# Row norms applied to the products, square sums as a tree on GpSimd, and another order of products, in a decoder layer on one core

### What is the reference?

```python
def rmsnorm(x, g):
    y = x * lax.rsqrt(jnp.mean(x * x, axis=-1, keepdims=True) + EPS)
    return y * g

def swiglu(x, wg, wu, wd):
    return (jax.nn.silu(x @ wg) * (x @ wu)) @ wd

def layer(h, p, prm, q_pos, attend, conv_hist):
    h = h + 0.5 * swiglu(rmsnorm(h, g_ff1), w1_gate, w1_up, w1_down)      # norm 0
    mix, ckv, kpe, conv_state = token_mix(rmsnorm(h, g_mix), ...)         # norm 1
    h = h + mix
    h = h + 0.5 * swiglu(rmsnorm(h, g_ff2), w2_gate, w2_up, w2_down)      # norm 2
    gate = jax.nn.sigmoid(rmsnorm(h, g_ple) @ w_pg + b_pg)                # norm 3
    return h + gate * (p @ w_pp), ...
# the final rmsnorm of h with g_final is norm 4
```

### What was edited?

- Norms 0, 2 and 3: `n_hi` and `n_lo` are made from h times gain alone (`raw_high`, `raw_low`, chunk by chunk), without the reciprocal root. It is applied on DVE to the gate and up products instead (to the gate product alone in the embedding gate), before silu or sigmoid, in every hidden step and every pair. `rstd` gets a copy for each row block. Norms 1 and 4 keep `norm_scale`.
- The 8 squares are added on POOL by a tree of three adds (`square_sum`) instead of DVE's reduce. The last row sum of all is made of four chunks added on POOL and four that PE sums directly.
- The first loads: gains first, x of r = 0 in two halves, weight slots between them.
- In the bodies but the last, PE makes hidden 5 before down 1, and down tiles in plain order. The row sums of norm 0 and 2 come after hidden steps, the one of r = 0 of norms 1 and 3 between gate and up of hidden 4.
- The final stores are issued by SP, the last block's in four parts.

The diff, cut to its core:

```diff
@@ sync
-        for r in range(NRB):
+        sp.dma_start(gain[:, :], gains).then_inc(gain_in, 16)
+        sp.dma_start(h[:, 0:KC // 2, rows(0)], xT[:, 0:KC // 2, rows(0)]).then_inc(x_half, 16)
+        sp.dma_start(raw[0][:, :], wstream[0]).then_inc(raw_in[0], 16)
+        sp.dma_start(h[:, KC // 2:KC, rows(0)], xT[:, KC // 2:KC, rows(0)]).then_inc(x_in[0], 16)
+        sp.dma_start(raw[1][:, :], wstream[1]).then_inc(raw_in[1], 16)
+        for r in range(1, NRB):
             sp.dma_start(h[:, :, rows(r)], xT[:, :, rows(r)]).then_inc(x_in[r], 16)
...
@@ gpsimd
+        def square_sum(norm, r):
+            k = NRB * norm + r
+            pool.wait_ge(sq_ready, k + 1)
+            nc.gpsimd.tensor_tensor(sq[:, 0:4, :], sq[:, 0:4, :], sq[:, 4:8, :], ALU.add).then_inc(pool_sum, 1)
+            pool.wait_ge(pool_sum, 2 * k + 1)
+            nc.gpsimd.tensor_tensor(sq[:, 0:2, :], sq[:, 0:2, :], sq[:, 2:4, :], ALU.add).then_inc(pool_sum, 1)
+            pool.wait_ge(pool_sum, 2 * k + 2)
+            if k:
+                pool.wait_ge(one_ready, SUM_Y[(k - 1) // NRB][(k - 1) % NRB] + 1)
+            nc.gpsimd.tensor_tensor(red[:, :], sq[:, 0, :], sq[:, 1, :], ALU.add).then_inc(sq_summed, 1)
@@ tensor, ffn
                 hidden(0)
-                hidden(1, (lambda: norm_sum(norm, 2, y0 - 1)) if first else None)
+                for r in sums if first else ():
+                    norm_sum(norm, r)
+                    break
+                hidden(1)
                 hidden(2)
+                for r in sums[1:] if first else ():
+                    norm_sum(norm, r)
                 down(0)
                 hidden(3)
+                if first:
+                    norm_sum(norm, 2)
+                hidden(4, (lambda: norm_sum(norm + 1, 0)) if last else None)
                 if last:
-                    norm_sum(norm + 1, 0, yl + KC)
-                hidden(4)
-                down(1)
-                hidden(5)
+                    down(1)
+                    hidden(5)
+                else:
+                    hidden(5)
+                    down(1)
                 down(2)
@@ scalar
+        def raw_high(r, g0, sem_, val, part=range(KC)):
+            act.wait_ge(sem_, val)
+            for c in part:
+                nc.scalar.activation(n_hi[:, c, rows(r)], h[:, c, rows(r)], ACT.Copy,
+                                     scale=gain[:, g0 + c:g0 + c + 1]).then_inc(n_high, 1)
...
         act.wait_ge(ready0, 2)
+        act.wait_ge(gain_in, 16)
+        raw_high(0, G_FF1, x_half, 16, range(KC // 2))
+        high(N_FF1, 0)
+        raw_high(0, G_FF1, x_in[0], 16, range(KC // 2, KC))
         squares(0, 0, x_in[0], 16)
-        high(N_FF1, 0)
         high(N_FF1 + 1, 1)
-        norm_root(0, 0, Y_NORM1, then_high=False)
-        squares(0, 1, x_in[1], 16)
-        norm_high(0, 0)
         high(N_FF1 + 2, 2)
         high(N_FF1 + 3, 3)
-        norm_root(0, 1, Y_NORM1 + 1)
-        squares(0, 2, x_in[2], 16)
+        raw_high(1, G_FF1, x_in[1], 16)
+        norm_root(0, 0)
+        squares(0, 1, x_in[1], 16)
@@ scalar, embedding gate: the last row block
+            if i == 21:
+                act.wait_ge(sq_summed, 4 * NRB + 2)
+                nc.scalar.activation(sq[:, 0:4, :], h[:, 0:4, rows(2)], ACT.Square).then_inc(sq_ready, 1)
+                square_chunk(4)
+            if i == 22:
+                square_chunk(5)
+        square_chunk(6)
+        nc.scalar.activation(stat[:, 0:1], stat[:, 23:24], ACT.Sqrt)
+        square_chunk(7)
+        norm_root(4, 2)
@@ vector
+        def raw_low(norm, r, g0, part=range(KC)):
+            for c in part:
+                ve.wait_ge(n_high, n_count(norm, r) - KC + c + 1)
+                nc.vector.scalar_tensor_tensor(out=n_lo[:, c, rows(r)], in0=h[:, c, rows(r)],
+                                               scalar=gain[:, g0 + c:g0 + c + 1],
+                                               in1=n_hi[:, c, rows(r)].bitcast(f32), op0=ALU.mult, op1=ALU.subtract)\
+                    .then_inc(n_ready, 1)
@@ vector, ffn, hidden(t)
-                    ve.wait_ge(act_gate, 6 * g + (t0 + t + 1))
-                    nc.vector.tensor_tensor(prod[:, t % 2, :], gact[:, t % 2, :],
-                                            ps[:, 2 * ((t0 + t) % 2) + 1, 0:RB], ALU.mult).then_inc(pair_free, 1)
+                    nc.vector.tensor_tensor(gact[:, t % 2, :], ps[:, b, 0:RB], rstd[:, r, :], ALU.mult)\
+                        .then_inc(gate_scaled, 1)
+                    nc.vector.tensor_tensor(prod[:, t % 2, :], ps[:, b + 1, 0:RB], rstd[:, r, :], ALU.mult)\
+                        .then_inc(pair_free, 1)
+                    ve.wait_ge(act_gate, 6 * g + (t0 + t + 1))
+                    ve.wait_ge(pair_free, 6 * g + (t0 + t + 3))
+                    nc.vector.tensor_tensor(prod[:, t % 2, :], gact[:, t % 2, :], prod[:, t % 2, :], ALU.mult)\
+                        .then_inc(prod_ready, 1)
@@ vector, ffn, body
                 hidden(1)
-                if first:
-                    norm_low(norm, 2)
-                else:
+                if not first:
                     low(n0 + 5, (ring0 + 5) % RING, 6 * g)
+                elif not t0:
+                    raw_low(norm, 2, g_this)
+                    norm_recip(norm, 1)
                 hidden(2)
                 adds(0, 0, KC)
...
                 hidden(4)
                 if last:
+                    adds(1, 0, 4)
+                    if not norm:
+                        norm_low(norm + 1, 0)
                     next_low(0)
+                    next_low(1)
+                    adds(1, 4, KC)
+                    if norm:
+                        raw_low(norm + 1, 1, g_next)
+                    hidden(5)
+                else:
                     next_low(0)
+                    next_low(1)
+                    hidden(5)
+                    adds(1, 0, KC)
                 adds(2, 0, 4)
@@ vector, embedding gate
             if i == 0:
                 embed_low(2)
-                norm_low(3, 1)
+                raw_low(3, 2, G_PLE)
```

More of the change, by code:

```diff
@@ L356, in _ @@
             sp.dma_start(raw[n % RAW][:, :], wstream[n]).then_inc(raw_in[n % RAW], 16)
+        for r in range(NRB):
+            for x in range(4) if r == NRB - 1 else (0,):
+                c = slice(2 * x, 2 * x + 2) if r == NRB - 1 else slice(0, KC)
+                sp.wait_ge(n32_ready, n32_count(4, r) - (3 - x if r == NRB - 1 else 0))
+                sp.dma_start(yT[:, c, rows(r)], n32[:, c, :]).then_inc(y_out, 16)
     @block.gpsimd
@@ L370, in _ @@
         nc.gpsimd.memset(stat[:, 22:23], 0.0).then_inc(av_lo, 2)
-        pool.wait_ge(n_ready, 2 * NRB)
+        def square_sum(norm, r):
[8 more added lines that the diff above has]
+            nc.gpsimd.tensor_tensor(red[:, :], sq[:, 0, :], sq[:, 1, :], ALU.add).then_inc(sq_summed, 1)
+        for norm in range(2):
+            for r in range(NRB):
+                square_sum(norm, r)
+        pool.wait_ge(n_ready, n_count(1, 2))
         nc.gpsimd.memset(vext[:, :, 0:HIST], 0.0).then_inc(ready0, 1)
@@ L399, in _ @@
             done += 2
-        for r in range(NRB):
-            pool.wait_ge(n32_ready, 4 * NRB + r + 1)
-            pool.dma_start(yT[:, :, rows(r)], n32[:, :, :]).then_inc(y_out, 16)
-        pool.wait_ge(y_out, 16 * NRB)
+        for norm in range(2, 5):
+            for r in range(NRB if norm < 4 else NRB - 1):
+                square_sum(norm, r)
+        k = 4 * NRB + 2
+        pool.wait_ge(sq_ready, k + 1)
+        nc.gpsimd.tensor_tensor(sq[:, 0:2, :], sq[:, 0:2, :], sq[:, 2:4, :], ALU.add).then_inc(pool_sum, 1)
+        pool.wait_ge(pool_sum, 2 * k + 1)
+        pool.wait_ge(one_ready, SUM_Y[4][1] + 1)
+        nc.gpsimd.tensor_tensor(red[:, :], sq[:, 0, :], sq[:, 1, :], ALU.add).then_inc(sq_summed, 1)
+        pool.wait_ge(y_out, 16 * (NRB + 3))
         pool.wait_ge(out_state, 16 * (3 + CC))
@@ L440, in hidden @@
                     pe.wait_ge(w_split, 6 * g + (n0 + 2 * f + 1))
-                    pe.wait_ge(n_ready, NRB * norm + r + 1)
                     pe.wait_ge(pair_free, 6 * g + (t0 + t + 1))
                     b = 2 * ((t0 + t) % 2)
-                    contract(ps[:, b, 0:RB], (ring0 + 2 * f) % RING, r)
+                    contract(ps[:, b, 0:RB], (ring0 + 2 * f) % RING, r,
+                             counts=n_count(norm, r) if first and not f else None)
                     if between:
@@ L456, in down @@
                 def down(r):
-                    y = y0 + KC * r + (last and r > 0)
+                    y = y0 + KC * r + (last and r > 0) - (first and r == 0)
                     pe.wait_ge(w_split, 6 * g + (n0 + 6))
                     o0 = 0
-                    if r == NRB - 1:
+                    if last and r == NRB - 1:
                         pe.wait_ge(hid_ready, 6 * g + (t0h + 2 * r + 1))
@@ L783, in _ @@
             if i == 3:
-                norm_sum(3, 2, Y_PLE - 1)
+                norm_sum(3, 2)
             if i in (17, 21):
```

(28 more changed lines are left out.)

225 lines of the change are left out of this document (108 added, 117 removed).

### What does the profiler show before the change?

How to read it: one execution, slowest core, us unless ns; L and a number is a source line. 1 busy time by engine, 2 the same in 40 slices (tenths; PEclk the granted TensorE clock), 3 DMA queues, 4 the chain that set the end, 5 groups by cost and what they waited for, 6 DMA issues and landing times.

```text
span 2552.2 us, 36828 instructions
## 1 busy us (share of the span) xinstructions
PE 2334.8 (91%) x14466; PEld 2153.4 (84%) x14466; DVE 1276.2 (50%) x1891; ACT 616.9 (24%) x977; POOL 389.0 (15%) x249
## 2 busy tenths in 40 slices
PE   4999999999999998788877879899999999999896
PEld 3999999999999997445444559899999999999895
DVE  7333333333336544887788865533333333334746
ACT  4111111111113132333332342311111111112423
POOL 0000000000000000999999000000000000000000
PEclk9999999999999999788888989999999999999998
DMA  4111111111110113100014520111111111111201
GB/s 138 34 42 41 49 42 40 49 49 49 48 43 30 51 36 47 17 13 13 0 45 118 144 67 17 50 50 50 44 47 41 41 41 49 41 41 50 68 24 68
DMA packets 53229, 123.01 MB, mean 48 GB/s; under 512 B 9889, under 2 KB 29778, under 8 KB 52962
## 3 DMA queue, kind: packets, MB, share of 16 engines
q1 hardware_dynamic: 47826, 113.02, 15.3%
q10 hardware_dynamic: 4032, 4.13, 0.6%
q0 software_dynamic: 1296, 4.82, 0.6%
HBM read 115.85 MB, written 6.09 MB: 48 GB/s over the span
## 4 chain that ended last, share of the span: by engine, by line
PE 70%; DVE 15%; issue 6%; ACT 6%; DMA 1%; SPq 1%; ACTq 0%; DVEq 0%; POOL 0%; POOLq 0%
PE ps L412 21%; PE ps L414 20%; PE ps L413 20%; PE ps L579 3%; DVE red L1128 2%; DVE cacc L1439 2%; DVE n L1142 2%; PE ps L604 1%; ACT whi L795 1%; PE ps L594 1%; DVE prod L1170 1%; DVE wlo L1120 1%; DVE h L1160 1%; ACT pr L977 1%; DVE n_lo L1149 1%
## 5 line engine op out<-in xcount | busy, mean ns | idle before, releaser
L412 PE MATMUL ps<-n_hi,wlo 128*128 128x352 f32 x2832 | 925.8, 327 | 13.1 <-DVE n_lo L1530 4.6
L414 PE MATMUL ps<-n_hi,whi 128*128 128x352 f32 x2832 | 915.4, 323 | 0.0
L413 PE MATMUL ps<-n_lo,whi 128*128 128x352 f32 x2832 | 914.3, 323 | 0.0
L412 PEld LDWEIGHTS ps<-n_hi,wlo 128*128 128x128 f32 x2832 | 536.4, 189 | 18.5 <-issue 6.5
L413 PEld LDWEIGHTS ps<-n_lo,whi 128*128 128x128 f32 x2832 | 537.8, 190 | 2.4 <-issue 1.0
L414 PEld LDWEIGHTS ps<-n_hi,whi 128*128 128x128 f32 x2832 | 537.0, 190 | 0.0
L1170 DVE TENSOR_TENSOR prod<-gact,ps 128x352 f32<-128x352 f32 x132 | 68.7, 521 | 731.8 <-ACT gact L828 731.8
L412 PE MATMUL ps<-hid_hi,wlo 128*128 128x352 f32 x1104 | 365.3, 331 | 26.6 <-DVE h L1160 13.8
L414 PE MATMUL ps<-hid_hi,whi 128*128 128x352 f32 x1104 | 358.0, 324 | 0.0
L413 PE MATMUL ps<-hid_lo,whi 128*128 128x352 f32 x1104 | 357.6, 324 | 0.0
L828 ACT ACTIVATE gact<-ps 128x352 f32<-128x352 f32 x132 | 61.3, 464 | 1128.8 <-PE ps L414 1128.8
(11 more groups left out here) (167 smaller groups left out, 1827.5 us busy)
## 6 DMA issues: line engine op xcount, KB each, us to landing
raw<-in_wstream SPq DMA_DIRECT2D x167, 512.0 KB, 3.6
ctile<-in_cache SPq DMA_DIRECT2D x100, 144.0 KB, 2.4
h<-in_xT SPq DMA_DIRECT2D x3, 1408.0 KB, 10.9
out_yT<-n POOLq DMA_DIRECT2D x3, 1408.0 KB, 5.9
ctile<-in_cache ACTq DMA_DIRECT2D x28, 144.0 KB, 2.8
pw<-in_pairw SPq DMA_DIRECT2D x4, 800.0 KB, 4.4
out_ckvT<-ckv SPq DMA_DIRECT2D x1, 1056.0 KB, 9.0
cs<-in_trig SPq DMA_DIRECT2D x1, 528.0 KB, 5.3
```

Of the source, the lines that this page charges most:

```text
L412: nc.tensor.matmul(out, w_l, x_h, start=first, stop=False)
L413: nc.tensor.matmul(out, w_h, x_l, start=False, stop=False)
L414: return nc.tensor.matmul(out, w_h, x_h, start=False, stop=last)
```

### What were the times without the change?

| what | value |
|---|---|
| median of 3 runs | 2549.93 us (2546.79 to 2551.59) |
| span of the profiled execution | 2552.2 us |
| PE busy | 2334.8 us (91%) |
| DVE, ACT, POOL busy | 1276.2, 616.9, 389.0 us |
| mean granted clock of PE | 0.957 |

### What was expected?

PE was taken to bound the kernel, busy 642.9 of 650 us in the first feed-forward's loop. Terms -17 - 23.4 + 1.5 - 13.8 + 6 + 2.5 - 8.5 = -52.7 against the median 2549.9 gave 2497 us, range 2468 to 2524.

### Faster or slower?

Faster: a run takes 2.5% less time than it did.

The changed kernel takes 2485.1 us (median of 4 runs, 2482.15 to 2490.46); the kernel before took 2550.0 on the same chip (median of 4). The ratio is 0.9754, 95% interval 0.974 to 0.9769: 65 us less, where 52.7 were forecast (2497). The profiled execution of after has a span of 2480.4, 71.8 less than that of before; of these, some 7 us lie in the two executions that were profiled and not in the medians.

A forecast was written before the change was run, and what follows sets the result against it.

The forecast's parts named there:

- step 2: Loop, 18 bodies: hidden 5 ahead of down 1 covers two waits, 1.3 us a body, -23.4 us; bounds 0 to -23.4.
- rival B: The loop keeps its stalls: hand-offs eat the 0.6 us of cover, the loop's gain falls to 0, 2520 us; chance 0.15.
- step 1: Start of the first feed-forward: first product at about 11.9 instead of 33.4 us, -17 us; bounds -14 and -22.
- The sign of a weight slot in the first 40 us: Prediction is wrong if a weight slot's wait there, assumed to run beside other work, ends last instead.
- sign of 10 us or more of waiting in down 0: First body: a wait of 10 us or more in down 0, before hidden 3 ends near 70 instead of 86.5.
- step 3: Tree of squares: about 6 us of POOL adds, each holding up DVE operations with both inputs in SBUF.
- Rival A: Nothing is blocked: POOL and DVE run side by side where the tree falls, 25 us less, 2472; chance 0.20.
- rival C: The tree sets the pace: the change loses from a tree of 12.6 us on, 2569 at 15 us; chance 0.05.
- step 4: Last body of the first feed-forward and input projection: waits of about 2.8, 2.2 and 4.4, +1.5 us; bounds +3, -8.6.
- step 5: Start of the second feed-forward: old waits and slow restarts go, no new wait, -13.8 us; bounds -12 to -14.
- step 6: Second feed-forward's last body and embedding gate: two waits of about 7, +6 us; two sums of norm 4, +2.5 us.
- step 7: The end, from pair 23 to the span's end: 16.9 instead of 25.4 us, -8.5 us; bounds -6 to -9.5.

The follow-up runs named there:

- the order alone: The kernel before with only hidden 5 moved ahead of down 1 and down 2 in plain order, in the 20 bodies not last: 2517.3 us, ratio 0.9877.
- the old order: The changed kernel with down 1 put back ahead of hidden 5 and down 2 split, in the 20 bodies not last: 2541.3 us, ratio 0.9977.
- the added adds: The changed kernel with the tree cut to its last add, the other two adds run behind it on unused data in norms 0, 2, 3: 2471.3 us.
- one fill: The kernel before with one GpSimd fill of 1024 columns (about 1 us) ahead of its first convolution tap: 2548.4 us.
- four fills: The kernel before with four GpSimd fills of 1024 columns (about 4 us) ahead of its first convolution tap: 2550.8 us.
- the reordered kernel: The changed kernel with work moved out of the waits on ACT, DVE and PE, and fewer GpSimd adds in norm 4's r = 1 sum: 2446.6 us.

### Why was the prediction right, and where not?

- **The bound and the loop (step 2).** Right in place and mechanism: no idle row in 18 bodies, 31 us by the order alone. The term was mis-sized: 28.2 instead of 23.4. I had read one body (70.11) and a pace worked out as 68.8; the nine bodies take 70.2 on average in before and 68.65 in after, 1.55 a body. The warning that the scaling eats into the cover was right, and bigger than it looked: in the old order it costs 1.3 us a body more. The cover in the new order held; rival B is out.
- **The start (step 1).** -16.8 against -17, and by its own chain: the wait at down 0 was forecast until 53 and 57, and ended at 52.9 and 56.6; down 0 was to end at 62, and did at 62.4. That the total fits to 0.2 is partly luck: its parts, -16.8, 0.6 and a loop body's 1.3, make -17.5. And the sign of 10 us or more of waiting in down 0 was missed: PE's idle rows there are 1.93, 5.20 and 1.58, together 8.7. The sign of a weight slot in the first 40 us came, but small: the step let the fourth one land unnoticed, and ACT waits 1.45 us for it, until 22.43, ahead of `raw_high` of block 1. What the step did not see is that this chain was an order of instructions and no necessity: with root and reciprocal of block 1 ahead of `raw_high` and `raw_low` of block 2, and the adds of down 0 ahead of hidden 2, 10.5 us more go.
- **The tree (step 3).** Priced at 6, measured 6.2 us; that it blocks VectorE for whole instructions was the assumption on which 25 us hung, and the added adds show it in the last body of the second feed-forward and at pair 3; at norm 1 it is read from the rows. Rival A is out, rival C too (from 12.6 us on).
- **Last body of the first feed-forward (step 4).** Waits of 2.8, 2.2 and 4.4 were forecast; 2.51, 3.06 and 4.56 came. The stage: +0.2 against +1.5. The price of a stall did not hold throughout: the forecast let some 3.3 us at the lower clock follow any idle time of some 2 us or more, and behind 2.51 and 3.06 the granted clock stayed at 1.00. Behind 2.36 us of idle time at 907.11, in the input projection, it was 0.51, so the length of a wait alone does not tell.
- **Second start (step 5).** -13.1 against -13.8, no new wait.
- **Last body and gate (step 6).** Waits of 7 and 7 were forecast, 6.24 and 6.37 came; with the sums of norm 4 +8.7 against +8.5. Their shares were off: the two sums cost 1.64 and 2.97 idle where 1.7 each was forecast. The forecast named a wait for slot g3 as a sign of being wrong, though its own step has pair 3 wait for g3 behind `raw_low`; the wait ended just so (DVE `wlo`, 6.37).
- **The end (step 7).** -9.2 against -8.5. The last store is issued 12.9 us behind the end of the last pair's product (2477.1 - 2464.2), about 14 forecast. Timeline of SP, after:

```profile
2474.11 0.42 SPq L381 DMA_DIRECT2D out_yT<-n  x1
...
2477.09 0.37 SPq L381 DMA_DIRECT2D out_yT<-n  x1
```

- **What was not in the sum.** The stretch of attention and convolution, -13.4 in the two traces. It is the largest part of the 12 us by which 2497 missed 2485.1: the loop gives 4.8 of these, the other terms under 1 together, and the rest, some 6.5, is what this stretch keeps between the medians (an estimate: 13.4 less the 6.9 by which the two profiled executions differ from the medians, if all of these lie in that stretch).

### What carries over to other kernels?

Before an operation is added to a chain that runs beside the main engine, count how much cover its slot in the order has: the same two scalings cost 1.3 us a body in the old order and nothing in the new one, so order and work must be changed together. Work given to GpSimd is not free while VectorE has operations with both inputs in SBUF: place it where VectorE reads PSUM or stands idle, or move the blocked operations out of the way. Moving work out of the waits won 37 us here, where the whole tree had cost 28, though not all that was moved had been blocked by it. A wait costs its idle row plus what PE loses behind it; look at the granted clock there, and sum both. Even at the full clock two waits of 0.67 us together made a loop body 1.5 us longer.

### What did the runs show of the hardware?

- Two engines that shut each other out can fall into a lasting pattern: in the two traces of one kernel a round of both took 8.6 and 7.05 us. The whole stretch came out at 530.9 and 519.6, only in part by this pattern. Differences of that size in such a stretch are no evidence on a change.
- A fixed delay of GpSimd didn't move before to the short stretch: 530.7 us with one fill, 534.3 with four. One fill shifted little: GpSimd's first tap came 44.4 instead of 44.0 us into the stretch, and VectorE's first shuffle of `qraw` 9.55 instead of 9.66 us behind it. With four fills the tap came at 48.5 and the shuffle 4.96 behind it.
- ACT's first load of cache pages took long to issue in all five traces without the new norms (2.34 to 2.59 us), and 0.39 in after and in all others with them. Code and place are the same; the runs don't show why. It can't set the length of the stretch alone, since the slow trace of the reordered kernel has 0.39 too.
